# Three gate and query layers of a second mixer computed from stacked operands in 256-column pieces

## The diff under test

The layers `hq1` (the second query half), `gb0`, `gb1` (both halves of the gate `gb`) and `ga1` (the second half of `ga`) go from two units of `unit` to two units of `piece` each: eight units in all, with the same bytes. For each of them ScalarE now copies one half of the bank to SBUF (`second_half`) and VectorE adds the other half to it (`joined`), which frees the bank; the tanh then reads SBUF. In the second mixer the adds for `gb00` to `gb11` stand in VectorE's steps 2 to 5, each behind the `lo` of that step and ahead of the running sums. The banks of `ff1`, `fb1`, `zg1`, `gb`, `wb` and `wa` change places. Each piece waits for the reader of its bank one unit back but one: `gb10` waits for the add of `gb00`, `gb11` for that of `gb01`, `wb0` for that of `gb10`, `wb1` for that of `gb11`.

```diff
@@ tensor
-        linear("hq1", HA, 0, None, a_evac.on(("zi1", 1)), lambda i: mixer(0, 9 + i))
-        unit("ff1", 0, HA, 1, None, v_mix.on(("zg", 0)))
+        piece("hq10", HA, 0, None, a_evac.on(("zi1", 1)))
+        mixer(0, 9)
+        piece("hq11", HA, 1, None, v_mix.on(("zg", 0)))
+        mixer(0, 10)
+        unit("ff1", 0, HA, 0, None, v_evac.on("hq10"))
...
-        linear("zg1", HA, 1, None, a_mix.on(("sig", 1, 0)))
-        linear("gb0", HA, 0, None, a_mix.on(("sig", 1, 1)), lambda i: mixer(1, 1 + i))
-        linear("gb1", HA, 1, None, v_mix.on(("zg", 1)), lambda i: mixer(1, 3 + i))
-        linear("wb0", BO, 0, lambda k: v_split.on("bo"), a_stat.on(("tanh", "gb0")), lambda i: mixer(1, 5), K=4)
-        linear("wb1", BO, 1, None, a_stat.on(("tanh", "gb1")), lambda i: mixer(1, 6), K=4)
+        linear("zg1", HA, 0, None, a_mix.on(("sig", 1, 0)))
+        gb_free = (a_mix.on(("sig", 1, 1)), v_mix.on(("zg", 1)), v_evac.on("gb00"), v_evac.on("gb01"))
+        for t, name in enumerate(GB):
+            piece(name, HA, 1 - t % 2, None, gb_free[t])
+            mixer(1, 1 + t)
+        linear("wb0", BO, 1, lambda k: v_split.on("bo"), v_evac.on("gb10"), lambda i: mixer(1, 5), K=4)
+        linear("wb1", BO, 0, None, v_evac.on("gb11"), lambda i: mixer(1, 6), K=4)
         linear("ga0", HA, 3, None, v_evac.on("bo"), lambda i: mixer(1, 7 + i))
-        linear("ga1", HA, 1, None, v_evac.on("wb1"), lambda i: mixer(1, 9 + i))
+        piece("ga10", HA, 1, None, v_evac.on("wb0"))
+        mixer(1, 9)
+        piece("ga11", HA, 0, None, v_evac.on("wb1"))
+        mixer(1, 10)
@@ scalar
+        def second_half(name, s, dst):
+            e.wait_ge(*whole(name))
+            e.activation(dst, split_sums(s)[1], ACT.Copy).then_inc(*a_evac.up(name))
...
-        tanh_q(1)
+        second_half("hq10", 0, q_t[:, 0:2, :])
+        second_half("hq11", 1, q_t[:, 2:4, :])
         mix_norm(0)
+        tanh_q(1)
...
+        for t, name in enumerate(GB):
+            slot(U[name][0][0], 1, 1 + t)
+            e.wait_ge(*(v_split.on("bo") if t < 2 else v_mix.on(("zg", 1))))
+            second_half(name, 1 - t % 2, gb[:, 2 * t:2 * t + 2, :])
+            if t == 2:
+                tanh_b(0)
@@ vector
+        def joined(name, s, copied, dst):
+            e.wait_ge(*a_evac.on(name))
+            e.tensor_tensor(dst, split_sums(s)[0], copied, ALU.add).then_inc(*v_evac.up(name))
...
-        for name, t in (("gb0", 1), ("gb1", 3)):
-            for k, (u, _, _) in enumerate(U[name]):
-                slot(u, 1, t + k)
+        def joined_b(t):
+            gi = gb[:, 2 * t:2 * t + 2, :]
+            joined(GB[t], 1 - t % 2, gi, gi)
+
+        for t, name in enumerate(GB):
+            lo(U[name][0][0] + 2)
+            if t:
+                joined_b(t - 1)
+            mix_exps(1, 1 + t)
+            mix_scores(1, t)
         for i in range(2):
             name, gi = f"wb{i}", gb[:, 4 * i:4 * i + 4, :]
-            slot(U[name][0][0], 1, 5 + i)
+            lo(U[name][0][0] + 2)
+            if i == 0:
+                joined_b(3)
+            mix_exps(1, 5 + i)
+            mix_scores(1, 4 + i)
...
-        lo(U["ga1"][0][0] + 2)
+        lo(U["ga10"][0][0] + 2)
         mix_scores(1, 8)
-        lo(U["ga1"][1][0] + 2)
+        lo(U["ga11"][0][0] + 2)
+        joined("ga10", 1, ga[:, 4:6, :], ga[:, 4:6, :])
+        joined("ga11", 0, ga[:, 6:8, :], ga[:, 6:8, :])
```

More of the change, by code:

```diff
@@ L226, in build @@
     x_kept = nc.dram_tensor("x_columns", [P, 8 * T], F32).ap().rearrange("p (k t) -> p k t", k=8)
+    GB = ("gb00", "gb01", "gb10", "gb11")
     def split_sums(s):
@@ L383, in build @@
     U["zg0"] = cols(w2, 4096, 512, 8)
-    U["hq1"] = cols(w2, 512, 512, 8)
+    for i in range(2):
+        U[f"hq1{i}"] = cols(w2, 512 + 256 * i, 256, 8)
     gate_units(1)
     U["zg1"] = cols(w2, 4608, 512, 8)
-    for i in range(2):
-        U[f"gb{i}"] = cols(w2, 7168 + 512 * i, 512, 8)
+    for i in range(4):
+        U[f"gb{i // 2}{i % 2}"] = cols(w2, 7168 + 256 * i, 256, 8)
     for i in range(2):
         U[f"wb{i}"] = cols(flat("w_b_2"), 512 * i, 512, 4)
+    U["ga0"] = cols(w2, 6144, 512, 8)
     for i in range(2):
-        U[f"ga{i}"] = cols(w2, 6144 + 512 * i, 512, 8)
+        U[f"ga1{i}"] = cols(w2, 6656 + 256 * i, 256, 8)
     U["wa0"], U["wa1"] = cols2(flat("w_a_2"), 0, 512, 8)
@@ L511, in sync @@
         ffn("a")
-        fetch_for("ff0", "fb0", "hq0", "zv", "zu", "zi0", "zi1", "zg0", "hq1")
-        fetch_for("ff1", "fb1", "zg1", "gb0", "gb1", "wb0", "wb1", "ga0", "ga1")
+        fetch_for("ff0", "fb0", "hq0", "zv", "zu", "zi0", "zi1", "zg0", "hq10", "hq11")
+        fetch_for("ff1", "fb1", "zg1", *GB, "wb0", "wb1", "ga0", "ga10", "ga11")
         for k in range(2):
@@ L1160, in tensor @@
         linear("zg0", HA, 1, None, a_evac.on(("zi0", 1)), lambda i: mixer(0, 7 + i))
-        linear("hq1", HA, 0, None, a_evac.on(("zi1", 1)), lambda i: mixer(0, 9 + i))
-        unit("ff1", 0, HA, 1, None, v_mix.on(("zg", 0)))
+        piece("hq10", HA, 0, None, a_evac.on(("zi1", 1)))
[3 more added lines that the diff above has]
+        unit("ff1", 0, HA, 0, None, v_evac.on("hq10"))
         mixer(0, 11)
-        unit("ff1", 1, HA, 1)
-        unit("fb1", 0, HA, 0, None, v_mix.on(("q", 1)))
+        unit("ff1", 1, HA, 0)
+        unit("fb1", 0, HA, 1, None, v_evac.on("hq11"))
         e.wait_ge(*v_evac.on("ws"))
@@ L1175, in tensor @@
         mm.then_inc(*pe_sum.up("spatial"))
-        unit("fb1", 1, HA, 0)
-        linear("zg1", HA, 1, None, a_mix.on(("sig", 1, 0)))
-        linear("gb0", HA, 0, None, a_mix.on(("sig", 1, 1)), lambda i: mixer(1, 1 + i))
-        linear("gb1", HA, 1, None, v_mix.on(("zg", 1)), lambda i: mixer(1, 3 + i))
-        linear("wb0", BO, 0, lambda k: v_split.on("bo"), a_stat.on(("tanh", "gb0")), lambda i: mixer(1, 5), K=4)
-        linear("wb1", BO, 1, None, a_stat.on(("tanh", "gb1")), lambda i: mixer(1, 6), K=4)
+        unit("fb1", 1, HA, 1)
+        linear("zg1", HA, 0, None, a_mix.on(("sig", 1, 0)))
[5 more added lines that the diff above has]
+        linear("wb1", BO, 0, None, v_evac.on("gb11"), lambda i: mixer(1, 6), K=4)
         linear("ga0", HA, 3, None, v_evac.on("bo"), lambda i: mixer(1, 7 + i))
-        linear("ga1", HA, 1, None, v_evac.on("wb1"), lambda i: mixer(1, 9 + i))
+        piece("ga10", HA, 1, None, v_evac.on("wb0"))
+        mixer(1, 9)
+        piece("ga11", HA, 0, None, v_evac.on("wb1"))
+        mixer(1, 10)
         def ao_ready(k):
             return v_split.on(("ao", k // 4, k % 4 // 2))
-        unit("wa0", 0, AO, 0, ao_ready, v_evac.on("wb0"))
+        unit("wa0", 0, AO, 1, ao_ready, v_evac.on("ga10"))
         mixer(1, 11)
-        unit("wa1", 0, AO, 1, ao_ready, a_stat.on(("tanh", "ga1")))
-        unit("wa0", 1, AO, 0, ao_ready, by_column=False)
-        unit("wa1", 1, AO, 1, ao_ready)
+        unit("wa1", 0, AO, 0, ao_ready, v_evac.on("ga11"))
+        unit("wa0", 1, AO, 1, ao_ready, by_column=False)
+        unit("wa1", 1, AO, 0, ao_ready)
         paired(("wo0", "wo1"), ML, (2, 3), lambda k: v_split.on(("ml", k // 4, k % 4 // 2)),
@@ L1195, in tensor @@
         e.wait_ge(s_p, 16)
-        e.wait_ge(*v_evac.on(("wa", 0, 1)))
+        e.wait_ge(*v_evac.on(("wa", 1, 1)))
         for k in range(2):
@@ L1201, in tensor @@
         mm.then_inc(*pe_turn.up("p"))
-        piece("wo2", ML, 1, None, v_evac.on(("wa", 1, 1)))
+        piece("wo2", ML, 1, None, v_evac.on(("wa", 0, 1)))
         piece("wo3", ML, 2, None, v_evac.on(("mix", 0)), last=True, direct=(0, 1),
@@ L1729, in half_sigmoids @@
             else:
-                z_ = wide(banks[1 - j][:, :])
+                z_ = wide(banks[j][:, :])
                 e.wait_ge(*whole(("ff1", "fb1")[j]))
@@ L1750, in tanh_q @@
         def tanh_q(i):
-            e.wait_ge(*whole(f"hq{i}"))
-            e.activation(q_t[:, :, :], wide(banks[1 - i][:, :]), ACT.Tanh, bias=zero, scale=0.5).then_inc(
-                *a_mix.up(("tanh q", i)))
+            if i == 0:
+                e.wait_ge(*whole("hq0"))
+                z_ = wide(banks[1][:, :])
+            else:
+                e.wait_ge(*v_evac.on("hq11"))
+                z_ = q[:, :, :]
+            e.activation(q_t[:, :, :], z_, ACT.Tanh, bias=zero, scale=0.5).then_inc(*a_mix.up(("tanh q", i)))
+        def second_half(name, s, dst):
+            e.wait_ge(*whole(name))
+            e.activation(dst, split_sums(s)[1], ACT.Copy).then_inc(*a_evac.up(name))
         def h2_hi(g):
@@ L1808, in tanh_zg @@
                 e.wait_ge(*v_mix.on(("q", 1)))
-            e.activation(zt[:, :, :], wide(banks[1][:, :]), ACT.Tanh, bias=zero, scale=0.5).then_inc(
+            e.activation(zt[:, :, :], wide(banks[1 - i][:, :]), ACT.Tanh, bias=zero, scale=0.5).then_inc(
                 *a_mix.up(("tanh zg", i)))
@@ L1814, in scalar @@
         tanh_zg(0)
-        hi(U["hq1"][0][0] + 2)
+        hi(U["hq10"][0][0] + 2)
         mix_scores(0, 8)
-        hi(U["hq1"][1][0] + 2)
+        hi(U["hq11"][0][0] + 2)
```

(53 more changed lines are left out.)

## The program it belongs to

```python
z = jnp.einsum('bsd,dn->bsn', h, w_in[l])
zq, zf_f, zf_b, zi, zg, zu, zv, ga, gb = jnp.split(z, offsets, axis=-1)
a_out = hgrn2_mixer(zq, zf_f, zf_b, zi, zg, lb_fwd_all[l], lb_bwd_all[l], hg_norm[l])   # 8 heads
b_out = spatial_gating(zu, zv, sg_w[l], sg_b[l], sg_ln_g[l], sg_ln_b[l])
merged = (jax.nn.sigmoid(ga) * jnp.einsum('bsv,vd->bsd', a_out, w_a[l])
          + jax.nn.sigmoid(gb) * jnp.einsum('bsw,wd->bsd', b_out, w_b[l]))
mix = jnp.einsum('bsd,de->bse', merged, w_out[l])
# inside hgrn2_mixer: q = silu(zq), o = rms_norm_2(o_fwd + o_bwd) * silu(zg)
```

## The kernel as it stood

| what | value |
|---|---|
| median of 3 runs | 1026.74 us (1026.61 to 1026.97) |
| the profiled execution's own time | 1027.02 us |
| its span in the profile | 1025.2 us |
| PE busy | 1019.2 us, 99% |
| PE weight loads busy | 914.1 us, 89% |
| DVE (VectorE) busy | 764.3 us, 75% |
| ACT (ScalarE) busy | 614.0 us, 60% |
| chain that ended last | PE 98%, DVE 1%, ACT 1% |
| granted PE clock | 9 (90% or more of full) in all 40 slices |

### Profiler output for the unedited kernel

How to read it: one execution, slowest core, us unless ns; L and a number is a source line. 1 busy time by engine, 2 the same in 40 slices (tenths; PEclk the granted TensorE clock), 3 DMA queues, 4 the chain that set the end, 5 groups by cost and what they waited for, 6 DMA issues and landing times.

```text
span 1025.2 us, 17044 instructions
## 1 busy us (share of the span) xinstructions
PE 1019.2 (99%) x7262; PEld 914.1 (89%) x7262; DVE 764.3 (75%) x924; ACT 614.0 (60%) x744; POOL 4.7 (0%) x9
## 2 busy tenths in 40 slices
PE   9999999999999999999999999999999999999998
PEld 8998877888888888888899989999999888888887
DVE  5688865678666787776578998689948987776456
ACT  6765566437563565554457985799655665455343
POOL 1000000000000000000000000000000000000000
PEclk9999999999999999999999999999999999999999
DMA  8975454756535576555555656355344575664641
GB/s 294 281 232 167 139 185 127 248 165 197 175 122 164 164 257 194 178 192 183 188 174 165 190 156 191 99 170 186 126 163 156 171 235 181 194 195 145 230 149 42
DMA packets 152731, 183.79 MB, mean 179 GB/s; under 512 B 14148, under 2 KB 114608, under 8 KB 152400
## 3 DMA queue, kind: packets, MB, share of 16 engines
q1 hardware_dynamic: 152296, 181.45, 55.9%
q10 hardware_dynamic: 360, 1.25, 0.4%
HBM read 180.40 MB, written 2.29 MB: 178 GB/s over the span
## 4 chain that ended last, share of the span: by engine, by line
PE 98%; DVE 1%; ACT 1%; issue 0%; DVEq 0%; ACTq 0%
PE ps L600 28%; PE ps L565 20%; PE ps L654 16%; PE ps L607 15%; PE ps L716 4%; PE ps L1238 2%; PE ps L722 2%; PE ps L1100 1%; PE ps L597 1%; PE ps L862 1%; PE ps L622 1%; PE ps L833 1%; PE ps L664 1%; PE ps L892 1%; PE ps L992 1%; PE ps L966 1%
## 5 line engine op out<-in xcount | busy, mean ns | idle before, releaser
L1970 DVE TENSOR_TENSOR wlo<-raw,whi 128x2048 fp32r<-128x2048 f32 (+3 forms) x170 | 378.2, 2228 | 121.5 <-ACT whi L1305 120.9
L1305 ACT ACTIVATE whi<-raw 128x2048 fp32r<-128x2048 f32 (+1 forms) x167 | 310.6, 1865 | 72.6 <-PE ps L607 38.5
L600 PE MATMUL ps<-ha,whi 128*128 128x512 f32 x800 | 192.3, 392 | 0.0
L600 PEld LDWEIGHTS ps<-ha,whi 128*128 128x128 f32 x800 | 147.3, 188 | 28.9 <-issue 0.2
L565 PE MATMUL ps<-ha,whi 128*128 128x256 f32 x944 | 172.9, 285 | 0.0
L565 PEld LDWEIGHTS ps<-ha,whi 128*128 128x128 f32 x944 | 147.1, 192 | 1.6 <-DVE wlo L1970 0.8
L565 PE MATMUL ps<-ha,wlo 128*128 128x256 f32 x472 | 133.5, 283 | 0.0
L607 PEld LDWEIGHTS ps<-ha,wlo 128*128 128x128 f32 x800 | 102.6, 191 | 3.9
L607 PE MATMUL ps<-ha,wlo 128*128 128x256 f32 x800 | 103.8, 283 | 0.0
L654 PE MATMUL ps<-whi,ha 128*128 128x512 f32 x320 | 100.4, 395 | 0.0
L565 PEld LDWEIGHTS ps<-ha,wlo 128*128 128x128 f32 x472 | 90.5, 192 | 0.0
(11 more groups left out here) (427 smaller groups left out, 1560.7 us busy)
## 6 DMA issues: line engine op xcount, KB each, us to landing
raw<-in_w_in SPq DMA_DIRECT2D x54, 1024.0 KB, 5.3
raw<-in_w_ffn_gate SPq DMA_DIRECT2D x11, 1024.0 KB, 5.3
raw<-in_w_ffn_up SPq DMA_DIRECT2D x11, 1024.0 KB, 5.3
raw<-in_w_gate SPq DMA_DIRECT2D x11, 1024.0 KB, 5.2
raw<-in_w_up SPq DMA_DIRECT2D x11, 1024.0 KB, 5.1
raw<-in_w_xkv SPq DMA_DIRECT2D x8, 1024.0 KB, 5.1
raw<-in_w_ffn_down SPq DMA_DIRECT2D x8, 1024.0 KB, 4.8
raw<-in_w_down SPq DMA_DIRECT2D x8, 1024.0 KB, 4.7
```

The costliest lines, as they stand in the source:

```text
L600: e.matmul(banks[s][:, at_:at_ + 512], wh[:, kk, c], H[2][:, :, k, :], start=k == 0, stop=False, skip_group_check=True)
L1305: e.activation(h, r, ACT.Copy).then_inc(*hi_done.up(n))
L1970: e.tensor_tensor(l, r, h.bitcast(F32), ALU.subtract).then_inc(*lo_done.up(n))
```

## A guess before measuring

PE was taken to bound the kernel nearly everywhere, but to follow VectorE in the second mixer: 4.1 us late at wb1, after gains are used up, less 0.5 us from ga1, 3.6 us slower, 1030.2 us, range 1027.0 to 1031.8.

## Measured

| | before | changed |
|---|---|---|
| median | 1026.74 us (1026.56 to 1026.97, 5 runs) | 1031.62 us (1030.10 to 1032.98, 5 runs) |
| the profiled execution's own time | 1027.02 us | 1030.19 us |
| its span | 1025.2 us | 1028.4 us |
| mean granted PE clock of the execution | 1.000 | 0.998 |

A forecast was written before the change was run, and what follows sets the result against it.

The forecast's parts named there:

- VectorE's step grows to 6.7 us and PE waits for each add: Second mixer: four adds of 0.6 to 0.69 us lengthen VectorE's gapless 6.08 us step to 6.7, and PE must wait.
- the 6.26 us of the forecast: Second mixer: PE's own time per step, 5.57 us for a stacked unit plus 0.69 us, against VectorE's 6.7 us.
- wb1 was forecast to start at 720.3 us: wb1 waits for VectorE's fourth add, until 720.3 us instead of 716.25, so 4.1 us late.
- gb01 waits 2 us for the gating of zg1: gb01 takes zg1's bank: due at 689.1 us, it waits for the gating that ends at 691.3, 2 us.
- gb10 starts at 700.2 us instead of 696.3: gb10 waits for the first add, which stands behind the low part that starts about 697.4 us.
- ga1 gives back 0.5 us, nothing else does: After wb1: ga1 recovers 0.5 us of the delay; no idle PE time behind takes up the rest.
- The eight shorter units save 2 to 3 us: All eight changed units: 5.57 us stacked against 5.95; two save only about 0.2 us, the others up to 0.38.
- The other side: the banks are free in time and 1024.1 us stays: Rival: waits for gating and adds come out shorter, the whole 2.6 us saving stays, 1024.1 us; chance of faster 0.12.

## Afterwards

### Why the prediction was right

Main cause, outright: a unit of the stacked second gate may take its PSUM bank only when VectorE has added up the unit before last, and VectorE, which works without a gap there, comes to the first of these adds late. PE, which in the kernel before waited for no bank there, starts the third unit (gb10) 3.7 us later than before (700.05 against 696.33 us), and is 3.9 us late at wb1, three units on. With everything else kept and only this gate taken back the kernel took 1026.41 us, 0.6 us less than the kernel before; with it the kernel took 1029.95 us, 3.0 us more than the kernel before, on another chip. The two kernels before differ by 0.07 us.

Two things keep the time up, and each hides part of the other, so their prices don't add up to one sum. One is the length of VectorE's own stream, four adds of 0.6 us longer. With three PSUM banks in turn no layer waits for a bank, and the kernel took 1028.81 us; with the four adds left out as well it took 1026.15 us, 2.7 us less. The other is the two banks: the third bank took off 1.1 us (1029.95 to 1028.81 us) with the adds, and 2.4 us (1028.57 to 1026.15 us) without them. With two banks, leaving out the adds took off only 1.4 us (1029.95 to 1028.57 us), since the wait for the gating of zg1 and the slow clock behind it then came to light. Where in VectorE's order the adds stand was not tried. ScalarE's copy for the first was ready at 694.27 us and VectorE began the add at 699.31; put ahead of the low part it would have freed the bank 2.2 us earlier, an estimate from these rows.

- *VectorE's step grows to 6.7 us and PE waits for each add.* The step is right: 6.67 us in the trace, 6.08 before. The waits are right for the first add (1.22 us); at gb11 and wb0 PE waited only some 0.15 us, since its own step is 3.86 + 1.91 + 0.69 = 6.46 us and not the 6.26 us of the forecast. At wb1 it came just as the add ended, since the unit ahead of it is not stacked and takes 6.01 + 0.69 = 6.70 us with its step. wb1 was forecast to start at 720.3 us and started at 720.11; only 0.1 us of its delay came after gb10.
- *gb01 waits 2 us for the gating of zg1.* Right in size (2.07 us), and without cost as long as gb10 has to wait for the add: with gb01 in a third bank and every wait for an add kept, PE stood still for 4.42 us in front of gb10 until the same add, and the kernel took 1032.05 us. With the adds left out and this wait kept, the kernel took 1028.57 us, 1.5 us above the kernel before.
- *gb10 starts at 700.2 us instead of 696.3.* Right: 700.05 instead of 696.33.
- *ga1 gives back 0.5 us, nothing else does.* Nearly right, 0.7 us: the delay went from 3.9 us at wb1 to 3.1 us at wa0, of which the wait for the mixer's step 8 that the kernel before had is a part.
- *The eight shorter units save 2 to 3 us.* Wrong: the price of the stacked unit was read far from any mixer step, 3.66 + 1.91 us. Beside one it is 3.86 + 1.91 = 5.77 us, so a unit saves 0.18 us and eight save 1.4 us. The sum hardly suffered, since VectorE and not PE sets the pace there.
- *The other side: the banks are free in time and 1024.1 us stays.* The three-bank kernel made them free, and took 1028.81 us. Even with the adds gone too it took 1026.15 us: PE waited 0.73 us for VectorE's product of the mixer's step 8.
- *Left out of the sum: the clock.* The granted clock fell to half behind the wait at gb01, and the unit took 1.7 us longer (5.54 us for its 16 wide matmuls against 3.82). In the profiled execution the wait for the first add, due anyway, hid it: PE came 1.2 us too early for gb10 all the same.

The forecast, 1030.2 us, met the profiled execution (1030.19 us) and the later runs (1029.95 us). The match to 0.3 us is luck beyond what the sum can give: 1026.74 + 3.6 is 1030.3 us, the sum left out the clock, which happened to be hidden, and executions of this one kernel lie up to 2.9 us apart. The first five runs had a median of 1031.62 us, 1.4 us above the forecast and just inside the range that ended at 1031.8; what the slower ones have besides stays open.

### What to carry to other kernels

A layer form that saves the busiest engine 0.18 us and costs the next one 0.60 us pays only where that next one has gaps; look at its timeline in the very stage, not at its share of the span (75% here, and no gap for some 50 us in the second mixer). Ask of every new reader of a PSUM bank how many units later the bank is taken again: where the readers stand behind another engine's work for the next unit, two banks tie the engines together, and a third took that wait away here. Ask too at which place of that engine's order the reader stands, since the bank stays taken until its turn comes. The Trainium skill's page "Perfetto Trace Analysis", section Matmuls, advises to let independent groups of matmuls rotate through different banks, so that emptying one overlaps the next group. It names no count for this; here two banks in turn were too few, and three took 1028.81 against 1029.95 us. Rotation did not help against the time that the adds themselves take of VectorE.

### What the runs showed of the hardware

The granted clock of PE fell to its lower level (0.50, that is 1.2 of 2.4 GHz) behind a wait of 2.07 us that came right after 64 small matmuls: 16 wide matmuls then took 5.54 us instead of 3.82. It did not fall behind a wait of 1.76 us in the three-bank kernel, which came behind matmuls of 256 columns; the granted clock stayed at 1.00 and the next 16 wide matmuls took 3.90 us. Behind 4.42 us it had fallen before PE began again, and the 16 matmuls took 6.00 us. The fall behind 2.07 us stands in three traces (twice the changed kernel, once the two-bank kernel without adds), the other two cases in one each; what decides between them no run here shows. The windows of the changed kernel, PE only, with from and to, length, PE's busy time and instructions, granted clock, DMA share and GB/s:

```profile
688.00:690.00 2.00, 0.62 (x64) 1.00 0.32 35
690.00:692.00 2.00, 1.31 (x5) 0.88 0.96 365
692.00:694.00 2.00, 2.00 (x6) 0.50 0.32 125
694.00:696.00 2.00, 2.00 (x8) 0.77 0.50 170
696.00:698.00 2.00, 2.00 (x18) 1.00 0.91 352
```

The fall comes after PE has begun again, not during the wait. In the two-bank kernel without adds the times fell into two groups 1.4 to 1.7 us apart, the faster at a mean clock of 0.999 or 1.000, the slower at 0.998; that the faster ones escaped the fall is inferred from these clocks, since only a slow one has a trace. The Trainium skill's page "TensorE: Matmul & The Clock Gate", in Part 1 under "What's actually happening", says of the slow matmuls at a kernel's start that their number is "run-variable". That is the rise of the clock and not its fall, and no run here tests whether the two groups have the same reason. So a wait of 2 us on an engine that is otherwise always busy can cost nearly as much again, and shortening one of two waits can make it worse, where it merges them.
